# A decoder layer with a state-space branch on eight cores: Toeplitz copies in long runs, state tiles, modulation blocks and reloads placed anew

**Profile.** One profiled execution on the slowest core, in us unless ns is written; L12 is line 12 of the kernel. 1 busy time (PEld: TensorE's weight loads), 2 busy tenths in 40 slices (PEclk: granted clock), 3 DMA queues, 4 the chain that ended last, 5 costly groups with the idle time before them and its releaser, 6 DMA issues.

```text
span 2067.3 us, 25037 instructions; the slowest of 8 cores (2043.8 to 2067.3 us)
## 1 busy us (share of the span) xinstructions
PE 1762.1 (85%) x9312; PEld 825.4 (40%) x9312; DVE 880.5 (43%) x1443; ACT 457.9 (22%) x801; POOL 85.6 (4%) x165
## 2 busy tenths in 40 slices
PE   0124599868898998999999999999999999999993
PEld 0023244423344443434445444444444444444441
DVE  3884344664533513322268673321243113411488
ACT  2133365434454311111006310001100110011000
POOL 0000000000000000000000000000000000000000
PEclk9997799978989899999999999999999999999997
DMA  9559662665536678566663586554344442353521
GB/s 182 129 122 164 166 127 42 117 113 102 114 83 129 127 148 219 119 142 140 138 150 72 97 148 121 114 104 80 62 82 82 82 78 45 74 110 65 119 89 74
DMA packets 50230, 231.17 MB, mean 112 GB/s; under 512 B 12336, under 2 KB 12720, under 8 KB 26160
## 3 DMA queue, kind: packets, MB, share of 16 engines
q0 software_dynamic: 23184, 168.31, 45.5%
q1 hardware_dynamic: 26928, 61.26, 9.6%
HBM read 379.89 MB, written 16.78 MB: 192 GB/s over the span
## 4 chain that ended last, share of the span: by engine, by line
PE 66%; DVE 14%; DMA 10%; issue 4%; ACT 3%; SPq 3%; DVEq 0%; ACTq 0%; POOLq 0%
PE bank L473 59%; DVE s_arena L869 7%; PE bank L532 5%; DMA s_arena<-x_prev 3%; DVE s_arena L877 3%; SPq L1320 3%; DMA s_arena<-x_own 2%; DMA s_arena<-w_ga 2%; DVE s_rstat L1112 1%; DMA s_arena<-w_gb 1%; DVE s_stat L882 1%; DMA s_arena<-spill 1%; PE bank L480 1%; DVE s_arena L1038 1%; DMA spill<-s_arena 1%
## 5 line engine op out<-in xcount | busy, mean ns | idle before, releaser
L473 PE MATMUL bank<-s_arena 128*128 128x512 bf16 x6688 | 1486.6, 385 | 63.7 <-ACT s_arena L809 30.9
L473 PEld LDWEIGHTS bank<-s_arena 128*128 128x128 bf16 x6688 | 658.6, 99 | 873.4 <-issue 114.7
L869 DVE TENSOR_TENSOR s_arena<-s_arena 128x512 f32<-128x512 f32 (+11 forms) x361 | 274.3, 773 | 57.9 <-DMA s_arena<-spill 17.2
L869 DVE TENSOR_TENSOR s_arena<-bank,s_arena 128x512 f32<-128x512 f32 (+2 forms) x208 | 140.9, 692 | 219.4 <-PE bank L473 212.7
L841 ACT ACTIVATE s_modbc<-bank 128x512 bf16<-128x512 f32 x128 | 77.0, 602 | 699.3 <-PE bank L473 675.4
L869 DVE TENSOR_TENSOR s_arena<-s_modbc 128x512 bf16<-128x512 bf16 x128 | 54.4, 426 | 325.0 <-ACT s_modbc L841 322.2
L869 DVE TENSOR_TENSOR s_arena<-s_arena,bank 128x512 f32<-128x512 f32 x64 | 44.0, 687 | 305.4 <-ACT s_arena L823 163.1
L480 PE MATMUL bank<-s_identb,s_arena 128*128 128x128 bf16 x384 | 32.6, 253 | 139.2 <-ACT s_arena L662 138.7
L532 PE MATMUL bank<-s_arena 128*128 128x512 bf16 x512 | 118.4, 391 | 11.7 <-DVE s_arena L874 11.4
L823 ACT ACTIVATE s_arena<-bank 128x512 f32<-128x512 f32 x64 | 38.1, 597 | 222.9 <-PE bank L473 209.0
L480 PEld LDWEIGHTS bank<-s_identb,s_arena 128*128 128x128 bf16 x384 | 29.2, 115 | 144.8 <-issue 141.7
(11 more groups left out here) (110 smaller groups left out, 743.4 us busy)
## 6 DMA issues: line engine op xcount, KB each, us to landing
s_arena<-w_ff POOLq DMA_DIRECT2D x64, 1024.0 KB, 8.7
s_arena<-w_ada POOLq DMA_DIRECT2D x48, 1024.0 KB, 16.4
s_arena<-x_own SPq DMA_DIRECT2D x16, 1024.0 KB, 15.6
s_arena<-x_prev SPq DMA_DIRECT2D x8, 1024.0 KB, 14.3
s_arena<-w_u POOLq DMA_DIRECT2D x8, 1024.0 KB, 21.5
s_arena<-w_gb POOLq DMA_DIRECT2D x8, 1024.0 KB, 11.9
spill<-s_arena SPq DMA_DIRECT2D x32, 256.0 KB, 4.1
s_arena<-w_ga POOLq DMA_DIRECT2D x8, 1024.0 KB, 14.3
```

The source lines that it names most:

```text
L473: ins = e.matmul(bk[:, 0:ncol], lhsT=lhs(kc), rhs=rhs(kc), start=(kc == 0), stop=(kc == nk - 1))
L869: return e.tensor_tensor(out=out, in0=a, in1=b, op=op)
```

**Starting point.**

| what | value |
|---|---|
| time, median of 3 runs | 2072.35 us (2067.74 to 2073.46) |
| profiled execution: its own time, span of its slowest core | 2068.87 us, 2067.3 us |
| busy: TensorE, VectorE, ScalarE | 1762.1, 880.5, 457.9 us |
| chain that ended last: TensorE, VectorE, transfers | 66%, 14%, 10% of the span |
| pieces of the chain on SyncE's queue, the Toeplitz copies | 8.79, 35.21, 3.21 and 1.77 us, from 169.64 us on |
| packets under 512 B | 12336 of 50230 |
| bytes moved by the core's transfer engines | 112 GB/s over the span, 182 in the first slice |

**Task.**

```python
mod = (silu(c) @ w_ada + b_ada)                      # six vectors of 2048
sh1, sc1, g1, sh2, sc2, g2 = split(mod, 6)
h = layernorm(x) * (1 + sc1) + sh1
u_ssm, u_pool, g_a, g_b = split(h @ w_in, [1024, 2048, 4096])
z = gelu(s5(u_ssm))              # 64 groups of 16 channels, 64 complex states each
y_a = (z @ w_val) * sigmoid(z @ w_gate)
y_b = pool(u_pool) @ w_pool_out  # trailing means of 2, 4, 8, 16 tokens
y = (sigmoid(g_a) * y_a + sigmoid(g_b) * y_b) @ w_out
x = layernorm(ALPHA * x + g1 * y, ln1_g, ln1_b)
h = layernorm(x) * (1 + sc2) + sh2
x = layernorm(ALPHA * x + g2 * (square(relu(h @ w_ff1)) @ w_ff2), ln2_g, ln2_b)
```

**Modification.** The Toeplitz matrix is kept with the group as its innermost index, so that each of its eight copies reads and writes one run for each partition; TensorE reads it with a stride of 64 elements. Six of the eight state tiles of the previous half stand between the groups of own u (four before) and two between the pooling projections; the scan gets a list entry of its own, `r2`; own `x`, `y` and `zt` stand one pair of groups later; `UgT` gets a second buffer. Four of the six modulation vectors are computed in blocks of 256 columns with a bias buffer in two halves. The value and gate weights share units. Each residual row has its own address and five rows are loaded ahead of the merge (four before). Each spilled tile is reloaded after its own spill.

```diff
 # fill_order
-            if n % 4 == 0:
-                o += [("ug", 0, n // 4)]
-            if n % 4 == 1:
-                o += [("s", 0, n // 4)]
+            b, r = n * 3 // 8, n * 3 % 8
+            if r < 3:
+                o += [("ug", 0, b)]
+            elif r < 6:
+                o += [("s", 0, b), ("r2", 0, b)]
...
-        if k8 % 2 == 0:
-            o += [("ug", 0, 4 + k8 // 2)]
+        if k8 in (0, 2):
+            o += [("ug", 0, 6 + k8 // 2)]
         o += [("up", k8, 1), ("upt", k8)]
-        if k8 % 2 == 0:
-            o += [("s", 0, 4 + k8 // 2)]
+        if k8 in (0, 2):
+            o += [("s", 0, 6 + k8 // 2), ("r2", 0, 6 + k8 // 2)]
...
-        if k8 % 2 == 1:
-            o += [("adc", 3, k8 // 2)]
+        o += [("adc", 3, k8)]
...
-        at.setdefault(p + 1, []).append([("x", b)] if b > 0 else [])
-        at.setdefault(p + 2, []).append([("y", b, 0), ("y", b, 1)])
-        at.setdefault(p + 4, []).append([("zt", b)])
+        at.setdefault(p + 2, []).append(("x", b))
+        at.setdefault(p + 3, []).extend([("y", b, 0), ("y", b, 1)])
+        at.setdefault(p + 5, []).append(("zt", b))
...
 # build
-        Tsb = carve(88 * KB, 16 * KB, BF16).rearrange("p (g n) -> p g n", g=64)
+        Tsb = carve(88 * KB, 16 * KB, BF16).rearrange("p (n g) -> p n g", g=64)
...
-        Kb = carve(0, 16 * KB, BF16).rearrange("p (g n) -> p g n", g=64)
-        Kb2 = Kb.rearrange("p (q t) n -> p q t n", t=2)
+        Kb = carve(0, 16 * KB, BF16).rearrange("p (n g) -> p n g", g=64)
+        Kb2 = Kb.rearrange("p n (q t) -> p q t n", t=2)
...
+        UgT += [lay(2048, BF16).rearrange("p (g c) -> p g c", g=8)]
...
-        xres = carve(130 * KB, 64 * KB, F32).rearrange("p (j d) -> p j d", j=8)
+        xr = [carve(o * KB, 8 * KB, F32) for o in (162, 170, 178, 186, 130, 138, 146, 154)]
...
 # TensorE
-                    w = units(name, wk)
-                    group(name, 16, lambda kc: crep[:, kc, :], lambda kc: w[kc // 8][:, kc % 8, :])
+                    w = units(name, ws)[0]
+                    group(name, 16, lambda kc: crep[:, kc, :], lambda kc: w[:, kc, :], ncol=256)
...
-                        ins = e.matmul(o, lhsT=UgT[:, 2 * gi + g2, :], rhs=Tsb[:, 8 * b + 2 * gi + g2, :], start=False, stop=True)
+                        ins = e.matmul(o, lhsT=UgT[b % 2][:, 2 * gi + g2, :], rhs=Tsb[:, :, 8 * b + 2 * gi + g2], start=False, stop=True)
...
 # ScalarE: turns and decay, with fewer instructions
-                    ins = e.activation(out=TS[n % 2][:, gi, :], in_=iota, func=AF.Identity, scale=sc, bias=ROUND)
+                e.activation(out=TS[n % 2], in_=TC[n % 2], func=AF.Identity, bias=ROUND).then_inc(turn_ready, 1)
...
 # SyncE
-                dma(Tsb[16 * k:16 * k + 16, :, 16 * k:128], Kb[0:16, :, 0:n], t_in)
+                dma(Tsb[16 * k:16 * k + 16, 16 * k:128, :], Kb[0:16, 0:n, :], t_in)
...
-                    e.wait_ge(*gone(("y", 7, 1)))
+                    for k in range(4):
+                        load_back(k)
                     for i in range(3):
                         e.wait_ge(spilled[i], 16 * len(range(i, 32, 3)))
-                    for k in range(4):
-                        dma(back[k], spill[k // 2, k % 2], back_in[k])
-                    for j in range(4, 8):
-                        dma(xres[:, j, :], xviews[1][:, j, :], xres_in[j])
+                    for j in range(5):
+                        dma(xr[j], xviews[1][:, j, :], xres_in[j])
...
+            def load_back(k):
+                e.wait_ge(spilled[k % 3], 16 * (k // 3 + 1))
+                dma(back[k % 4], spill[k // 2, k % 2], back_in[k % 4])
```

More of the change, by code:

```diff
@@ L88, in fill_order @@
         if b > 0:
-            at.setdefault(p - 1, []).append([("ug", 1, b)])
-            at.setdefault(p, []).append([("s", 1, b)])
-        at.setdefault(p + 1, []).append([("x", b)] if b > 0 else [])
-        at.setdefault(p + 2, []).append([("y", b, 0), ("y", b, 1)])
-        at.setdefault(p + 4, []).append([("zt", b)])
+            at.setdefault(p - 1, []).append(("ug", 1, b))
+            at.setdefault(p, []).append(("s", 1, b))
+            at.setdefault(p + 1, []).append(("r2", 1, b))
+        at.setdefault(p + 2, []).append(("x", b))
+        at.setdefault(p + 3, []).extend([("y", b, 0), ("y", b, 1)])
+        at.setdefault(p + 5, []).append(("zt", b))
     for p in range(32):
         m, h = p // 2, p % 2
[L96 to L100, removed]
+        o += [("yb", m, h), ("gb", m, h)] + at.get(p, [])
+        if p % 4 == 1:
+            o += [("adc", 4, p // 4)]
     for m in range(16):
@@ L104, in fill_order @@
             o += [("val", m, h), ("gate", m, h), ("ga", m, h)]
-        if m % 4 == 3:
-            o += [("adr", 2, m // 4)]
+        if m % 2 == 1:
+            o += [("adr", 2, m // 2)]
     for nb, j in row_blocks():
@@ L117, in fill_order @@
                 o += [("t7", 4 + f, 0), ("t7", 4 + f, 1)]
-            if qd == 0 and h == 1 and f in (11, 15):
-                o += [("adr", 5, f // 15)]
+            if qd == 0 and h == 1 and f in (9, 11, 13, 15):
+                o += [("adr", 5, (f - 9) // 2)]
         for nb, j in (last_blocks() if qd == 3 else row_blocks()):
             o += [("f2", qd, nb, j)]
-            if qd == 0 and nb < 2 and j == 7:
-                o += [("adr", 5, nb + 2)]
+            if qd == 0 and nb < 2 and j % 4 == 3:
+                o += [("adr", 5, 4 + 2 * nb + j // 4)]
     return o
@@ L132, in unit_of @@
     if k in ("adc", "adr"):
-        return [("ada", name[1], name[2], c) for c in range(2)]
+        return [("adh", name[1], name[2])]
     if k == "u":
@@ L139, in unit_of @@
         return [("wp",)]
-    if k in ("yb", "val", "gate"):
-        return [(k, name[1] // 4)]
+    if k == "yb":
+        return [("yb", name[1] // 4)]
+    if k in ("val", "gate"):
+        return [("vg", name[1] // 2)]
     if k in ("ga", "gb"):
@@ L158, in psum_plan @@
     for i, name in enumerate(order):
-        if name[0] == "x":
+        if name[0] in ("x", "r2"):
             continue
@@ L215, in build @@
     b_ada = din("b_ada", [1, 6 * D])
-    w_ada = din("w_ada", [48, 128, 4096])
+    w_ada = din("w_ada", [16, 128, 4096])
+    w_adh = din("w_adh", [32, 128, 4096])
     w_u = din("w_u", [4, 128, 4096])
@@ L220, in build @@
     w_gb = din("w_gb", [8, 128, 4096])
-    w_val = din("w_val", [4, 128, 4096])
-    w_gate = din("w_gate", [4, 128, 4096])
+    w_vg = din("w_vg", [8, 128, 4096])
     w_pool = din("w_pool", [128, 2048])
@@ L429, in build @@
         pooled_done = sem("pooled_done")
-        bada_in = sem("bada_in")
+        bada_in = [sem("bada_in%d" % i) for i in range(2)]
         spilled = [sem("spilled%d" % i) for i in range(3)]
@@ L554, in pe_program @@
                                 ins = e.matmul(ps[64 * g2:64 * g2 + 64, 4 + r, gi * 128:(gi + 1) * 128], lhsT=MinT[:, 4 * b + gi, r, 64 * g2:64 * g2 + 64],
-                                               rhs=UgT[:, 2 * gi + g2, :], start=True, stop=True)
+                                               rhs=UgT[b % 2 if own else 0][:, 2 * gi + g2, :], start=True, stop=True)
                     filled_by(ins, name)
@@ L610, in pe_program @@
                             e.wait_ge(*gone(("zt", b)))
-                    w = units(name, wk)[0]
-                    group(name, 8, lambda kc: w[:, kc, (m % 4) * 128:(m % 4 + 1) * 128], lambda kc: zT[:, kc, h * 512:(h + 1) * 512])
+                    w = units(name, ws)[0]
+                    k0 = 8 if kind == "gate" else 0
+                    group(name, 8, lambda kc: w[:, k0 + kc, (m % 2) * 128:(m % 2 + 1) * 128], lambda kc: zT[:, kc, h * 512:(h + 1) * 512])
                 elif kind == "wo":
@@ L694, in decay @@
                     e.activation(out=Mz[:, :, 0], in_=th8f[:, 0:4], func=AF.Identity, scale=0.0)
-                for gi in range(4):
-                    ins = e.activation(out=Mz[:, gi, 1:129], in_=iota[:, 0:128], func=AF.Identity, scale=0.0, bias=m8[:, 4 * b + gi:4 * b + gi + 1])
-                ins.then_inc(mz_ready, 1)
+                e.activation(out=Mz[:, :, 1:129], in_=m8[:, 4 * b:4 * b + 4].unsqueeze(2).broadcast_to([128, 4, 128]), func=AF.Copy).then_inc(mz_ready, 1)
             def shift_rows(name, dst):
@@ L775, in act_program @@
                         e.wait_ge(*full(("s", 0, 7)))
-                    elif own:
-                        e.wait_ge(*full(("y", b - 1, 1)))
-                    emptied_by(e.activation(out=UgT.rearrange("p g c -> p (g c)"), in_=bbf(name), func=AF.Copy), name)
+                    elif own and b > 1:
+                        e.wait_ge(*full(("y", b - 2, 1)))
+                    emptied_by(e.activation(out=UgT[b % 2 if own else 0].rearrange("p g c -> p (g c)"), in_=bbf(name), func=AF.Copy), name)
                     decay(n)
@@ L781, in act_program @@
                         turns(n + 1)
-                elif kind == "s":
-                    own, b = name[1:]
-                    n = tile_no(b, own)
```

(62 more changed lines are left out.)

33 lines of the change are left out of this document (16 added, 17 removed).

**Estimate beforehand.** Bound by TensorE, apart from a start bound by transfers and VectorE and a VectorE-bound tail. Credits 17 + 15 + 12 + 6 + 3 = 53 us, less 4 us, give 49 us: 2023 us, range 2000 to 2050.

**After the run.** Change in run time: -2.3%.

The changed kernel takes 2022.82 us (2020.81 to 2026.3) against 2070.64 us; the ratio is 0.9771, 95% interval 0.975 to 0.9792: 48 us less. Measured a second time, against the kernel before in the same session, it took 0.9794 (0.9764 to 0.9824). The profiled execution took 2026.3 us, its slowest core has a span of 2024.8 us (before 2068.87 and 2067.3).

What follows compares the result with a forecast made beforehand.

Steps and rivals of the forecast that it cites:

- Start: First stop, TensorE standing 24.4 us for the first own row behind the Toeplitz copies: long runs credited 17 us.
- Pooling projections: Second stop, TensorE waiting 30.9 us for evictions behind VectorE: two of four state tiles leave the stage, credited 15 us.
- a higher granted clock: Granted clock of TensorE, 0.85 and 0.89 in two stages: part returns when the stops go, credited 6 us.
- Own state tiles: Third stop, outputs waiting 15.0 us for VectorE: one pair of groups later, with a second buffer, credited 12 us.
- Weight units and reload: Earlier reload of spilled tiles and smoother weight units: about 3 us.
- The strided reads: Toeplitz operand read with a stride in 64 matmuls of 0.23 us each: 4 us charged, together with new waits.
- The forecast's way to a slower kernel: Toeplitz copies from 16 partitions take 101 us instead of 47, first stop grows 54 us: 2094 us; slower given 0.05.

**Why the prediction was right, and where it was not.**

The kernel went from 2070.6 to 2022.8 us because TensorE stands less behind VectorE and behind late weights between the pooling projections and the output projection. On the slowest cores of the profiled executions three waits of TensorE fell by 49 us in all: for the pooling evictions from 30.9 to 9.6 us, for the outputs of the own state tiles from 15.0 to 5.9, for gate weights from 18.6 to none. Another wait for VectorE rose from 11.2 to 17.4. The two stages in which they stand got 49.9 us shorter, and TensorE's granted clock in them rose from 0.85 to 0.90 and, up to the end of the own state tiles, from 0.89 to 0.92. With the places of the previous half's state tiles, the places of the own state tiles and the halved modulation blocks all put back, the gain fell from 43 us (ratio 0.9794) to 16 us (0.9923) against the same runs of the kernel before: 27 of the 43 us are shown to be theirs.

The forecast was 17 us at the start and, with all else added up and 4 us taken off, 32 us in those two stages. Measured were a loss of 7.3 us and a gain of 49.9. So one term was wholly wrong, and the others together were too small by nearly as much.

- Start: the Toeplitz copies in long runs were to bring the first own row 17 us earlier. Measured: 0 at the row (transposed at 233.9 us before, 233.8 after) and a loss at the end. The mechanism was right as far as it went: the copy of 192 KB landed in 7.9 us instead of 47.9, and the stop of 24.4 us behind the copies is gone. The step that failed is that the layout was priced by its copies and its reads alone. The source of the copies is also written in that layout, and 16 stores of ScalarE rose from 0.52 to 2.47 us each, 25 us of busy time in all on the way to the first group of u, which began 23.5 us later. With those stores alone at stride one, the row came at 218.8 us and the kernel took 2010.6 us, ratio 0.969 instead of 0.977 to 0.979: 15 us at the row, 17 to 22 at the end, the size of the credit. With the whole layout undone the kernel was 12 to 17 us faster.
- Pooling projections, two state tiles moved out of the stage, credited 15 us and a share of the 6 us that a higher granted clock was to give in this stage and the next: measured 18.4 us. With the two tiles put back in that stage alone, TensorE's waits for the evictions were 26.9 us again, the stage 20 us longer, and the kernel at 0.984 of the kernel before. Right.
- Own state tiles, outputs one pair of groups later, credited 12 us: put back, the waits of the outputs were 15.8 us, the stages from pooling to the output projection 11 to 14 us longer and the kernel at 0.985. Right. The second buffer of the transposed u stayed in that run, so the buffer alone does not do it.
- Weight units and reload, credited 3 us: too small, as far as known. The waits for gate weights were 18.6 us and are gone, and the stages from pooling to the output projection are 31.5 us shorter, where 12 and 3 us and a share of the 6 were credited. The halved modulation blocks ask for one unit where two were asked for and belong here: with blocks of 512 columns put back those stages were 13.7 us longer on the slowest core and the pooling stage 4.9 us shorter. Separate value and gate units, named in the forecast, changed nothing (0.9765). The earlier reload did not remove VectorE's wait but moved it: before, VectorE waited 17.2 us for the first spilled tile; after, it waits 9.7 us for the first and 19.8 us for the fifth, whose reload is issued behind five residual rows of 1 MB each.
- The strided reads, charged 4 us together with new waits: 64 matmuls rose by 0.145 us, 9.3 us of work, and without the layout the stages with them were 3 to 6 us shorter.
- The forecast's way to a slower kernel, copies at one transfer engine's pace taking 101 us, did not occur: the eight copies were issued from 190.8 to 200.1 us and each landed within 12 us of its issue. Before, by the chain, they took 49 us and not the 47 of the forecast.

That the sum met the time within 1 us is luck: the range was met by two errors that cancelled, not by every term being right. What stays open is which of the other parts that stayed (the shared units, the reload, the second buffer, the fewer ScalarE instructions) bring the 16 us that remain without the three; since the layout's loss is already taken off in them, these parts are worth some 28 to 33 us if the effects add. Open too is how large the blocks' own share is: 1 us against one measurement of the changed kernel, 6 against the other. On the four cores that do not wait for `w_gb` with large blocks, the stages behind pooling took no longer with them.

**What to carry to other kernels.**

A new layout has three prices: the copy, every read and every write. Look up the instruction that fills the source before counting on faster copies; here a store of 448 elements on 16 partitions went from 0.52 to 2.47 us and ate a stop of 24 us. Where TensorE runs its list in order, a wait of a few microseconds behind VectorE can be cured by a later place in the list: here twice, for 10 to 17 us each. Asking for one weight unit at a time instead of two took away a wait for weights in one place (the modulation blocks) and gained nothing at the end in another (value and gate). Read more cores than the slowest before pricing a wait for weights: here half the cores did not wait for `w_gb` at all.

**What the runs showed of the hardware.**

- A store of ScalarE from PSUM to SBUF in bf16 with a stride of 128 bytes took 4.8 times as long as one with stride one (2465 against 519 ns, 16x448 elements). VectorE's store of 16x64 with that stride took 0.43 us against 0.21.
- TensorE read a moving operand of 128x128 bf16 with a stride of 128 bytes in 375 ns against 230.
- Copies within SBUF from 16 partitions, beside weight loads: 192 KB in runs of 192 bytes landed 47.9 and 48.4 us after issue, in one run for each partition 7.9 and 12.5 us. One issue of the short runs held SyncE's queue for 35.2 us, of the long runs none over 2.4.
- The cores differ among themselves: spans of 2043.8 to 2067.3 us before, 2008.6 to 2024.8 after, so in these profiled executions the slowest core gained more (42.5 us) than the mean of all (2055.1 to 2018.6, 36.5 us). Before, one core of each pair (0 and 1, 2 and 3, 4 and 5, 6 and 7) took 19 to 26 us longer than the other, and in the profiled execution only the longer four waited for `w_gb`; after, the pairs differ by 0.3 to 18 us.
